# Two layers written out in the program in place of a loop on the engines

## What was changed

The outer loop becomes a loop of the program that writes the kernel, so each engine's instructions stand twice in a row, once with `l` = 0 and once with `l` = 1. Expressions in `l` become constants; those in the loop registers inside a layer (`it`, `t`) stay registers, as do these loops. SyncE's branch on `l < L - 1` is decided as the program is written. Each engine adds one increment of a semaphore that nothing waits for at the end of a layer. The clearing of the semaphores and the waits on it are as before.

```diff
@@ -321,6 +321,7 @@
         def next_layer(eng, l):
 
             eng.wait_ge(cleared, l + 2)
+            eng.sem_inc(S["sync_steps"], 1)
 
 
         @block.sync
@@ -366,7 +367,7 @@
             EARLY_ITEMS = 2
             for i in range(EARLY_ITEMS):
                 load_item(0, i)
-            with sp.Fori(0, L) as l:
+            for l in range(L):
                 for i in range(EARLY_ITEMS, N_MIX):
...
@@ -421,11 +422,9 @@
                               .then_inc(S["o_down_loaded" if j == 2 else "o_loaded"], 16)
                 with sp.Else():
                     sp.nop()
-                with sp.If(l < L - 1):
+                if l < L - 1:
                     for i in range(EARLY_ITEMS):
-                        load_item((l + 1) & 1, i)
-                with sp.Else():
-                    sp.nop()
+                        load_item(l + 1, i)
                 sp.wait_ge(arrived, 4 * l + 4)
                 sp.sem_inc(S["sync_steps"], 1)
                 sp.sem_clear(range(first[0], first[1] + 1))
@@ -440,7 +439,7 @@
-            with pool.Fori(0, L) as l:
+            for l in range(L):
@@ -532,7 +531,7 @@
-            with act.Fori(0, L) as l:
+            for l in range(L):
@@ -542,7 +541,7 @@
-                load(rbias[:, :], router_bias[bass.ds(l, 1), :].to_broadcast([P, NEXP]))
+                load(rbias[:, :], router_bias[l:l + 1, :].to_broadcast([P, NEXP]))
@@ -807,7 +806,7 @@
-            with dve.Fori(0, L) as l:
+            for l in range(L):
@@ -1273,7 +1272,7 @@
-            with pe.Fori(0, L) as l:
+            for l in range(L):
```

## The computation

```python
D_MODEL, SEQ, DEPTH, N_EXPERTS, EXPERT_HIDDEN = 1024, 256, 2, 64, 256

mod = einsum('bd,ldm->lbm', silu(c), w_ada) + b_ada[:, None, :]      # (2, 1, 6144)
for l in range(DEPTH):
    shift1, scale1, gate1, shift2, scale2, gate2 = split(mod[l], 6)
    h = rms_norm(x, norm1_g[l]) * (1 + scale1) + shift1
    p = h @ w_in[l]                                                  # 1024 x 3200
    mixed = concatenate([rwkv7_mixer(p[..., :1408], ...),
                         retention_mixer(p[..., 1408:2944]),
                         pool_mixer(p[..., 2944:], ...)]) @ w_out[l]
    x = x + gate1 * mixed
    h = rms_norm(x, norm2_g[l]) * (1 + scale2) + shift2
    x = x + gate2 * moe_ffn(h, w_router[l], router_bias[l], we_gate[l], we_up[l], we_down[l],
                            ws_gate[l], ws_up[l], ws_down[l])
return rms_norm(x, final_g)
```

## Where the time went without the edit

| | before |
|---|---|
| median of 3 runs | 1753.55 us (1751.4 to 1755.18) |
| profiled execution, its own time | 1749.04 us |
| its span in the trace | 1747.2 us |
| TensorE matmul busy | 1649.4 us (94%) |
| VectorE, ScalarE busy | 575.0 us (33%), 377.8 us (22%) |
| granted TensorE clock, mean | 0.98 |
| HBM read | 526.07 MB, 302 GB/s over the span |
| chain that ended last | TensorE 86%, DMA 5%, ScalarE 3%, VectorE 3%, issue 1% |

### Its profile

How to read it: one execution, slowest core, us unless ns; L and a number is a source line. 1 busy time by engine, 2 the same in 40 slices (tenths; PEclk the granted TensorE clock), 3 DMA queues, 4 the chain that set the end, 5 groups by cost and what they waited for, 6 DMA issues and landing times.

```text
span 1747.2 us, 29136 instructions
## 1 busy us (share of the span) xinstructions
PE 1649.4 (94%) x11884; PEld 1208.6 (69%) x11884; DVE 575.0 (33%) x1109; ACT 377.8 (22%) x711; POOL 19.5 (1%) x26
## 2 busy tenths in 40 slices
PE   4998999999999999999989989999999999999998
PEld 3786988766666666666558869887666666666665
DVE  6583866111111111111135838652111111111113
ACT  2032012222222222222121310031222222222222
POOL 0002000000000000000000020000000000000000
PEclk7999999999999999999999999999999999999998
DMA  9987001899999999994768880018999999999952
GB/s 386 379 289 256 1 1 59 351 417 416 417 405 392 399 394 397 393 400 197 265 242 323 289 283 2 1 49 328 417 416 417 412 386 398 390 404 395 399 227 97
DMA packets 128484, 528.17 MB, mean 302 GB/s; under 512 B 11350, under 2 KB 51228, under 8 KB 86812
## 3 DMA queue, kind: packets, MB, share of 16 engines
q1 hardware_dynamic: 124240, 525.47, 76.6%
q10 hardware_dynamic: 4172, 1.68, 0.4%
HBM read 526.07 MB, written 1.05 MB: 302 GB/s over the span
## 4 chain that ended last, share of the span: by engine, by line
PE 86%; DMA 5%; ACT 3%; DVE 3%; issue 1%; ACTq 1%; SPq 0%; PEld 0%; DVEq 0%; PEldq 0%
PE bank L1212 85%; ACT scratch L497 3%; DMA ring<-in_w_in 2%; DMA con<-in_consts 2%; PE bank L1215 1%; DVE scratch L939 1%; DMA ring<-in_w_ada 1%; DMA ring<-in_we_up 1%; ACTq L540 0%; ACT hT L520 0%; DVE scratch L960 0%; DVE scratch L957 0%; DVE scratch L958 0%; ACTq L482 0%; DVE rstd L1195 0%
## 5 line engine op out<-in xcount | busy, mean ns | idle before, releaser
L1212 PE MATMUL bank<-scratch 128*64 128x256 f32 (+6 forms) x4104 | 517.0, 376 | 13.5 <-ACT scratch L497 5.9
L1212 PEld LDWEIGHTS bank<-scratch 128*64 128x64 f32 (+2 forms) x4104 | 340.5, 158 | 175.7 <-issue 79.9
L1212 PE MATMUL bank<-ring,scratch 128*64 128x256 f32 (+1 forms) x2800 | 380.3, 427 | 4.4 <-DMA ring<-in_we_up 2.8
L497 ACT COPY scratch<-bank 128x512 f32<-128x512 f32 (+3 forms) x289 | 160.1, 561 | 947.5 <-PE bank L1212 923.8
L1212 PEld LDWEIGHTS bank<-ring,scratch 128*64 128x64 f32 x2800 | 199.6, 138 | 165.2 <-issue 83.0
L1212 PE MATMUL bank<-hT,ring 128*128 128x256 f32 x1184 | 265.7, 384 | 18.9 <-ACT hT L520 11.3
L1212 PEld LDWEIGHTS bank<-hT,ring 128*128 128x128 f32 x1184 | 225.7, 192 | 53.6 <-issue 11.8
L1128 DVE SCALAR_TENSOR_TENSOR y_lower<-bank,scratch,y_upper 128x512 fp32r<-128x512 f32 x128 | 96.1, 751 | 358.7 <-ACT y_upper L677 358.7
L677 ACT ACTIVATE y_upper<-bank,scratch 128x512 fp32r<-128x512 f32 x128 | 87.9, 687 | 268.1 <-PE bank L1212 268.1
L1118 DVE TENSOR_REDUCE scratch<-bank 64x1 f32<-64x2 f32 x64 | 9.7, 151 | 404.5 <-PE bank L1212 404.5
L1212 PE MATMUL bank<-onehots_turned,y_upper 128*128 128x256 f32 x512 | 126.1, 284 | 3.1 <-DVE y_lower L1128 3.1
(11 more groups left out here) (209 smaller groups left out, 936.7 us busy)
## 6 DMA issues: line engine op xcount, KB each, us to landing
ring<-in_we_gate SPq DMA_DIRECT2D x70, 1024.0 KB, 8.3
ring<-in_we_up SPq DMA_DIRECT2D x70, 1024.0 KB, 12.3
ring<-in_we_down SPq DMA_DIRECT2D x70, 1024.0 KB, 9.7
scratch<-in_we_gate SPq DMA_DIRECT2D x64, 1024.0 KB, 8.8
scratch<-in_we_up SPq DMA_DIRECT2D x64, 1024.0 KB, 12.9
scratch<-in_we_down SPq DMA_DIRECT2D x64, 1024.0 KB, 10.3
ring<-in_w_ada SPq DMA_DIRECT2D x48, 1024.0 KB, 9.5
ring<-in_w_in SPq DMA_DIRECT2D x24, 1024.0 KB, 8.9
```

What stands on the lines that cost most here:

```text
L497: nc.scalar.copy(out_, in_).then_inc(S[told], 1)
L1212: return nc.tensor.matmul(out_, lhsT, rhs, start=start, stop=stop, **kw)
```

## Measured

The kernel needs nearly the same time, 0.45% less.

With the layers written out the kernel takes 1743.58 us in the median of 15 runs (1737.21 to 1747.41); the kernel before took 1752.57 us in the median of 15 (1743.65 to 1756.76). The ratio of the runs is 0.9955, 95% interval 0.9941 to 0.9969: some 7.9 us less, between 5.4 and 10.3 (the two medians alone lie 9.0 apart). The whole interval is a gain of more than 0.2%. The profiled execution took 1745.6 us, at the upper end of its kernel's runs, while that of before (1749.04) lay low among its own, so this one pair of traces differs by only 3.4 us. Where time went is read from the traces; how much, from the runs.

The account below looks back on a forecast made before the run. TensorE was taken to bound the kernel almost everywhere, with the DMAs running beside it. From 1753.55 us, 5.6 for the turn and 0.5 for shorter issue came off: 1747.4, say 1747.5 us, range 1743.5 to 1751.5.

Parts of the forecast that it names:

- The main cause: Between the two layers: the outer loop's one turn costs 5.84 - 0.21 = 5.6 us, which writing out removes.
- The rival, a fetch of code that is paid elsewhere: Layer's head, inner loops and branches of the second copy: fetching is paid again, 1758 us; slower by over 0.2%: 0.05.
- constants in waits and addresses: Among the experts: about nothing gained from constants for register sums, at most part of 3.09 us in 200.
- The 0.5 us that was added for shorter issue of the small loads and waits: Small loads and waits: shorter issue gains 0.5 us on top of the turn.
- SyncE's clearing and turn: Between the layers: clearing semaphores isn't the gap's cause, as SyncE issues a new turn's load already at 901.85 us.
- VectorE's gap: After the closing norm: VectorE idles 5.84 us, waiting for nothing shown; normalise, modulate and TensorE's first matmul hang on it.
- the price of the gap: At the turn: 5.6 us saved once, kept to the end because the streaming behind moves forward too.

## Review

### Why the prediction was right, and where it fell short

**The main cause, confirmed.** The gain is the turn of the outer loop, once, between the layers. With it VectorE stood still for 5.84 us after the closing norm, and ScalarE and TensorE, which need its output, waited with it (TensorE 7.98 us, written out 2.44); with the layers written out it stands 0.23 us. The prediction put the difference at 5.6 us from the rows of before; the trace after shows 5.61, and TensorE's first matmul moves by the same 5.61. Putting 4.9 us of dummy work on VectorE at that place in the written-out kernel brought the time back to that of the kernel before (1752.17 us, ratio 1.0, interval 0.9983 to 1.0018).

**The rival, a fetch of code that is paid elsewhere: half right in its mechanism, wrong in its outcome.** The prediction named it as the way to 1758 us. The runs speak for a fetch of code that isn't at hand: the stop goes with the distance of a taken branch. In the written-out kernel a forward branch of VectorE over 1000 instructions, with no loop, cost 5.80 us between the layers; at the end of the kernel one over 20 cost 0.37 us and one over 600 cost 3.14. A packet of an instruction queue moved in the gaps over 300, 600 and 1000 instructions, and none while dummy work filled the same place. But code that simply comes next was at hand: the second copy of the layer is entered in 0.23 us, and the stretch through its experts takes 488.64 us where the looped one took 488.59. So what failed in this rival is that the second copy would pay again. The Trainium skill (Runtime: NRT & Kernel Launch, Instruction fetch mechanics) says that the sequencer fetches ahead in order alone and that "A taken branch whose target isn't in the current 2-page window forces a DMA fetch of the target page before execution can continue". With that rule the traces agree: the experts' loops turn without a visible gap (15.89 us for a pair with a turn and without), and far jumps pay 3.1 to 5.8 us.

**Nothing from constants in waits and addresses: right for the experts. The 0.5 us that was added for shorter issue of the small loads and waits found no support.** The 31 pairs behind the first take 488.63 us with constants and 488.58 with registers in the first layer, 488.64 and 488.59 in the second. With every address and wait in a register again, and no engine branching back over a layer, the kernel took 1739.99 us, ratio 0.9927 (0.9905 to 0.995), no slower than with constants (1743.58, 0.9955). What the change is described by, the constants, is not what it gains by.

**SyncE's clearing and turn were rightly read as harmless.** With SyncE and GpSimd left in their loops the kernel took 1744.1 us, ratio 0.9951.

**VectorE's gap was the one to read, but its turn is not the only one that costs.** With VectorE alone written out ScalarE stands 6.72 us at its own turn, TensorE starts 7.44 us after the start of the last reciprocal in place of 9.71 (4.10 when all are written out), and the time is 1754.77 us, no gain (ratio 1.0017, interval 0.9993 to 1.0041). The prediction treated the gap as VectorE's; to remove it, VectorE and ScalarE had to be freed together, as the change does. Whether TensorE's own turn would have cost anything no run shows. Nor is it explained why even the 2.3 us by which TensorE starts earlier did not show in the time.

**The term that was too small is the price of the gap.** The prediction took 5.6 us of idle time as 5.6 us of time and came to 1747.5 us; measured was 1743.58, inside the range by less than 0.1 us, as its lower end was 1743.5. The sum set out from 1753.55 us, the median of three runs of before; that of all 15 is 1752.57. The ratio is worth 7.9 us (5.4 to 10.3). That interval alone would still hold 5.6. All runs together do not: the three kernels without the gap (written out, with registers, with SyncE and GpSimd looped) average 1743.3 us over 31 runs; the kernel before and the one with dummy work in the gap average 1751.3 over 56. The difference is 8.0 us, plus or minus 1.5 when the spread of the single runs is taken as their error. So some 2.4 us more went with the gap, and they came back with the dummy work, not with registers. Waits for weights do not explain them: in the second mixer TensorE waited for its ring of weights 6.9 us in the trace before and 5.9 in the one after. What does differ between the runs is the clock: TensorE's mean granted clock averages 0.9801 in 29 runs of the kernel before and 0.9793 in the 12 with dummy work, but 0.9827 in the 15 of the written-out kernel. Where in the kernel that clock is won stays open. It isn't right behind the gap: there the traces show about the same loss before and after, as the last section works out.

### What to carry to other kernels

A loop on the engines over a long body can cost a stop at each turn, and each engine has to be looked at by itself: here 5.8 us on VectorE and 6.7 us on ScalarE, but about 0.5 us on SyncE (its first load of the second layer went out 0.81 us after the start of VectorE's last update of x, and 0.30 written out). The loops over the experts turned for nothing, TensorE's too, though its body of four pairs holds some 960 matmuls and weight loads (an estimate from 3010 of them in 200 us and 15.89 us for a pair): in the 300 us from 400 us on, among the experts, its longest wait was 0.2 us. Look at the row behind the last operation of the body for idle time that is put down to issue, compare it with the row where the loop is left, and multiply by the number of turns; writing the loop out pays by that and by little else, since registers in waits and addresses cost nothing where the engine that bounds the kernel stays busy. Write out all the engines that take part in the hand-over at the turn, or the next one's stop takes the place of the first. Look for the same stop at other branches that are taken over much code: on VectorE it was there for 300, 600 and 1000 instructions, and not for 20.

### What the runs showed of the hardware that was not expected

**The stop of VectorE at a far branch was shorter where the DMAs were idle.** It was 5.80 to 5.84 us in three kernels (the turn of the loop, and jumps over 1000 and over 300 instructions between the layers) while the DMAs carried 346 to 378 GB/s, and 3.14 us for a jump over 600 at the end of the kernel, where they carried nothing else. This is one stop in one trace, and the code around it differs too; that the traffic is the reason is not shown. A jump over 300 instructions cost as much as one over 1000.

**Around a wait of TensorE the granted clock falls, but behind the gap of the turn that cost no more than behind the short wait of the written-out kernel.** Windows of 4 us from the kernel with dummy work in the gap (busy time and count of PE, PEld, DVE, ACT and POOL, then granted clock, DMA share, GB/s):

```profile
912.00:916.00 4.00, 0.00 (x0) 0.00 (x0) 3.92 (x8) 0.08 (x1) 0.00 (x0) 0.51 0.59 246
916.00:920.00 4.00, 3.34 (x8) 2.74 (x9) 4.00 (x9) 3.96 (x8) 0.00 (x0) 0.50 0.09 26
920.00:924.00 4.00, 4.00 (x14) 3.28 (x14) 4.00 (x3) 0.00 (x0) 0.00 (x0) 0.71 0.67 161
```

and of the written-out kernel:

```profile
908.00:912.00 4.00, 2.47 (x7) 2.00 (x8) 3.96 (x10) 3.21 (x7) 0.00 (x0) 0.72 1.01 420
912.00:916.00 4.00, 4.00 (x17) 3.45 (x16) 4.00 (x4) 0.83 (x2) 0.00 (x0) 0.85 0.66 162
916.00:920.00 4.00, 4.00 (x20) 3.51 (x20) 2.02 (x1) 0.00 (x0) 0.00 (x0) 1.00 0.30 57
```

A clock of 0.5 is 1.2 GHz, 1.0 is 2.4 GHz. At full clock TensorE does 20 of these matmuls in 4 us. After a wait of 7.34 us it is at the lower level until about 922 us and does 8 and then 14; after one of 2.44 us it is there for only part of each window. Adding up 4 us times (1 - clock) over these windows gives 5.1 us of full-speed time lost with the dummy work and 1.7 us written out; the same windows of the kernel before (clock 0.59 from 912 us, 0.55 from 916) give 3.4.

But clock that is lost inside the gap costs nothing. Windows of half a microsecond put the lower level at 912.7 to 919.6 us in the kernel before and at 909.8 to 913.2 written out, and TensorE starts at 916.41 and at 909.53. So what is lost once TensorE works again is 1.6 us before and 1.7 written out: the same. Only the kernel with dummy work stands out, with 2.8 (lower level up to 922.3 us, TensorE from 916.66 on). So at this place the traces of before and after don't show the 2.4 us above the gap.

The second mixer, from TensorE's first matmul to the first pair of experts, varies by more than that. Its rows for the kernel before, for the one written out and for the one with VectorE alone written out:

```profile
916.41:1208.61 292.20, 274.73 (x1824) 238.13 (x1825) 175.96 (x300) 52.48 (x96) 9.65 (x11) 0.97 0.48 170
909.53:1203.65 294.12, 277.71 (x1824) 240.42 (x1825) 175.99 (x300) 52.60 (x96) 9.63 (x11) 0.96 0.48 172
910.30:1206.71 296.41, 278.59 (x1824) 241.16 (x1825) 172.63 (x294) 52.58 (x96) 9.64 (x11) 0.95 0.47 168
```

The matmuls are the same 1824, and of these three the longer has the lower clock. The three traces without the gap and the three with one (before, dummy work, VectorE alone) took 292.9 to 294.1 us and 291.2 to 296.4 us there, so one trace of each kernel can't say whether the gap has a share in it. This is why single profiles mislead here.

**The spread between runs is mostly clock.** Over the 82 runs whose clock is listed, a straight line with one level for each kernel gives 1.6 us for every 0.001 of mean granted clock and leaves 1.5 us of scatter. At equal clock the written-out kernel is 3.1 us faster than the kernel before and 2.6 us faster than the one with dummy work; the rest of their difference goes with the clock. The split is rough, as a low clock inside a gap lowers the mean and costs nothing: in the trace before, TensorE was at the lower level for 3.7 us inside the gap, which takes 0.001 off the mean. The kernel with VectorE alone written out is of the same kind: its clock is the lowest, 0.9782, and at equal clock it is 0.7 us faster than the kernel before, within the uncertainty of either. Why its clock was so low stays open, as does where the 2.4 us above the gap are lost.
